# Input products from 32 rows in four row groups, and experts in loading order through five equal ring buffers with the first round written out

## The edit

The masked copies of the input matrices go: `bd` holds two plain copies, and each product reads only 32 rows of them and of `uT`, in row group n % 4, into its own bank; the eight products of a group are ordered real first, then imaginary. The five weight buffers are one ring, k % 5, and experts load in the order 0 to 31, five ahead of the round. The first round is written out on every engine instead of being a loop over groups of four experts; in it GpSimd's indirect DMAs read their indices straight from the lists. Later rounds are a plain loop with no overlap of experts. SyncE waits for the scatters itself before it reads the rows back.

```diff
-RING = 4
-
-STEPS = 4
+RING = 5
+
+AGAIN = 4
 
 
 ROWS = 4
@@ -142,37 +142,37 @@
 
 
 
-    def __init__(self, k, i=0):
-        self.e = i * STEPS + k
+    def __init__(self, k, r=0, i=0):
+        self.e = i * AGAIN + k
         self.buf = k % 2
-        self.rows, self.turn = k % ROWS, i * (STEPS // ROWS) + k // ROWS
-        self.slot, self.lap = k % RING, i * (STEPS // RING) + k // RING
-        if k == NE - 1:
-            self.slot = RING
-
-    def loaded(self, r, n):
-
-        return n if self.slot == RING else (r * LAPS[self.slot] + self.lap + 1) * n
-
-
-LAPS = [len(range(s, NE - 1, RING)) for s in range(RING)]
-
-
-def experts(eng, first, count, step):
-
-
-
-    whole = count // STEPS
-
-    def steps(i):
-        for k in range(first, first + STEPS):
+        self.rows, self.turn = k % ROWS, i + k // ROWS
+        if isinstance(r, int):
+            self.slot, self.loads = k % RING, k // RING + 1
+        else:
+            self.slot, self.loads = k, LAPS[k] + (r - 1) * (NE // AGAIN) + i + 1
+
+    def loaded(self, n):
+
+        return self.loads * n
+
+
+LAPS = [len(range(s, NE, RING)) for s in range(RING)]
+
+
+def experts(eng, r, step):
+
+
+
+
+    if isinstance(r, int):
+        for k in range(NE):
+            step(k, 0)
+        return
+    for k in range(AGAIN):
+        step(k, 0)
+    with eng.Fori(1, NE // AGAIN) as i:
+        for k in range(AGAIN):
             step(k, i)
-
-    steps(0)
-    with eng.Fori(1, whole) as i:
-        steps(i)
-    for k in range(first + STEPS * whole, first + count):
-        step(k, 0)
...
-        bd4 = [r[:, 0:2048].rearrange("p (j c) -> p j c", j=4) for r in (QT, KT)]
+        bd = [r[:, 0:512] for r in (QT, KT)]
...
-            return [f"bu{2 * (4 * m + j) + a}" for j in range(4) for a in range(2)]
+            return [f"bu{2 * (4 * m + j) + a}" for a in range(2) for j in range(4)]
...
-            done = r * NE + (e - (RING - 1) if RING <= k < NE - 1 else 0)
+            if isinstance(r, int):
+                done = max(0, e - (RING - 1))
+            else:
+                done = r * NE + (0 if isinstance(i, int) else e - (AGAIN - 1))
             need(sp, "gate_up_done", done)
...
-            load_expert(sp, 0, NE - 1)
+            load_expert(sp, 0, 4)
...
-            def round_(r):
+            written = sp.alloc_register("rows_written")
+            sp.reg_add(written, 16 * NE // ROWS, 0)
+            sp.wait_ge(S("list_rows_written"), 16 * 6)
+            load_lists(0)
+            for k in range(RING, NE):
+                load_expert(sp, 0, k)
+
+            def later(r):
+                sp.wait_ge(S("lists_ready"), r)
                 load_lists(r)
-                experts(sp, RING, NE - 1 - RING, lambda k, i: load_expert(sp, r, k, i))
-
-            sp.wait_ge(S("list_rows_written"), 16 * 6)
-            round_(0)
-
-            def later(r):
-                for k in range(RING):
-                    load_expert(sp, r, k)
-                round_(r)
+                experts(sp, r, lambda k, i: load_expert(sp, r, k, i))
+                sp.reg_add(written, written, 16 * NE // ROWS)
 
             more_rounds(sp, later)
-
-            sp.wait_ge(S("pool_steps"), 3 + ROWS)
+            written = sp.snap(written, min_val=16 * NE // ROWS, max_val=ROUNDS * 16 * NE // ROWS)
+            for a in range(ROWS):
+                sp.wait_ge(S(f"scattered{a}"), written)
...
             def gather(r, k, i=0):
-                ex = Expert(k, i)
+                ex = Expert(k, r, i)
                 e, s = ex.e, ex.rows
                 need(pool, "x_T", r * NE + e - (ROWS - 1))
-                pool.tensor_copy(gsi[:, s:s + 1], gall[:, column_of(r, e)]).then_inc(S("gather_index"), 1)
-                pool.wait_ge(S("gather_index"), r * NE + e + 1)
-                last = limit(pool, 2 * T - 1, r * NE + e)
+                index = gall[:, k:k + 1]
+                if not isinstance(r, int):
+                    index = gsi[:, s:s + 1]
+                    pool.tensor_copy(index, gall[:, column_of(r, e)]).then_inc(S("gather_index"), 1)
+                    pool.wait_ge(S("gather_index"), (r - 1) * NE + e + 1)
                 pool.indirect_dma_start(out=Xg[s], out_offset=None, in_=xs_halves,
-                                        in_offset=bass.IndirectOffsetOnAxis(ap=gsi[:, s:s + 1], axis=0),
-                                        bounds_check=last, oob_is_err=False).then_inc(S(f"tokens{s}"), 16)
+                                        in_offset=bass.IndirectOffsetOnAxis(ap=index, axis=0),
+                                        bounds_check=limit(pool, 2 * T - 1, r * NE + e), oob_is_err=False).then_inc(S(f"tokens{s}"), 16)
 
             def scatter(r, k, i=0):
-                ex = Expert(k, i)
+                ex = Expert(k, r, i)
                 e, s = ex.e, ex.rows
                 pool.wait_ge(S("y_copied"), r * NE + e + 1)
 
                 need(pool, f"scattered{s}", (r * (NE // ROWS) + ex.turn) * 16)
-                pool.tensor_copy(ssi[:, s:s + 1], sall[:, column_of(r, e)]).then_inc(S("scatter_index"), 1)
-                pool.wait_ge(S("scatter_index"), r * NE + e + 1)
-                last = limit(pool, 4 * T - 1, r * NE + e)
-                pool.indirect_dma_start(out=y2_halves, out_offset=bass.IndirectOffsetOnAxis(ap=ssi[:, s:s + 1], axis=0),
-                                        in_=Yo[s], in_offset=None, bounds_check=last, oob_is_err=False).then_inc(S(f"scattered{s}"), 16)
-
-            def round_(r):
+                index = sall[:, k:k + 1]
+                if not isinstance(r, int):
+                    index = ssi[:, s:s + 1]
+                    pool.tensor_copy(index, sall[:, column_of(r, e)]).then_inc(S("scatter_index"), 1)
+                    pool.wait_ge(S("scatter_index"), (r - 1) * NE + e + 1)
+                pool.indirect_dma_start(out=y2_halves, out_offset=bass.IndirectOffsetOnAxis(ap=index, axis=0),
+                                        in_=Yo[s], in_offset=None, bounds_check=limit(pool, 4 * T - 1, r * NE + e),
+                                        oob_is_err=False).then_inc(S(f"scattered{s}"), 16)
+
+            pool.wait_ge(S("lists_ready"), 1)
+            for k in range(AHEAD):
+                gather(0, k)
+            for k in range(NE):
+                if k + AHEAD < NE:
+                    gather(0, k + AHEAD)
+                scatter(0, k)
+
+            def later(r):
                 pool.wait_ge(S("lists_ready"), r + 1)
-                for k in range(AHEAD):
-                    gather(r, k)
 
                 def step(k, i):
-                    gather(r, k + AHEAD, i)
+                    gather(r, k, i)
                     scatter(r, k, i)
 
-                experts(pool, 0, NE - AHEAD, step)
-                for k in range(NE - AHEAD, NE):
-                    scatter(r, k)
-                for s in range(ROWS):
-                    pool.wait_ge(S(f"scattered{s}"), (r + 1) * (16 * NE // ROWS))
-
-            round_(0)
-            more_rounds(pool, round_)
-            pool.memset(small[0:1, 150:151], 0.0).then_inc(S("pool_steps"), 1)
+                experts(pool, r, step)
+
+            more_rounds(pool, later)
...
-            def round_(r):
-                xT(r, 0)
-                gate_up(r, 0)
-                xT(r, 1)
-                h_T(r, 0)
-
+            xT(0, 0)
+            for k in range(NE):
+                gate_up(0, k)
+                if k + 1 < NE:
+                    xT(0, k + 1)
+                if k:
+                    down(0, k - 1)
+                h_T(0, k)
+            down(0, NE - 1)
+
+            def later(r):
                 def step(k, i):
+                    xT(r, k, i)
                     gate_up(r, k, i)
-                    xT(r, k + 1, i)
-                    down(r, k - 1, i)
                     h_T(r, k, i)
-
-                experts(pe, 1, NE - 2, step)
-                gate_up(r, NE - 1)
-                down(r, NE - 2)
-                h_T(r, NE - 1)
-                down(r, NE - 1)
-
-            round_(0)
-            more_rounds(pe, round_)
+                    down(r, k, i)
+
+                experts(pe, r, step)
+
+            more_rounds(pe, later)
...
-            def round_(r):
-                x_copy(r, 0)
-                tanh_(r, 0)
-                x_copy(r, 1)
-
+            x_copy(0, 0)
+            for k in range(NE):
+                tanh_(0, k)
+                if k + 1 < NE:
+                    x_copy(0, k + 1)
+                if k:
+                    y_copy(0, k - 1)
+            y_copy(0, NE - 1)
+
+            def later(r):
                 def step(k, i):
+                    x_copy(r, k, i)
                     tanh_(r, k, i)
-                    x_copy(r, k + 1, i)
-                    y_copy(r, k - 1, i)
-
-                experts(act, 1, NE - 2, step)
-                tanh_(r, NE - 1)
-                y_copy(r, NE - 2)
-                y_copy(r, NE - 1)
-
-            round_(0)
```

(46 more changed lines are left out.)

## The computation

```python
def s5_mixer(u, ...):
    # u: 512 channels = 32 groups x 16; 64 states in each group, complex
    bu_re = einsum('btgc,gpc->btgp', u, b_re)
    bu_im = einsum('btgc,gpc->btgp', u, b_im)
    ...            # scan over the states, y = C h + D u, gelu, gate

def hier_moe(x, p):
    ...            # group and top 2 experts of each token, weights -> gate (t, 32)
    hg = jnp.einsum('td,edf->tef', xs, p['w_gate'])     # 32 x 1024 x 256
    hu = jnp.einsum('td,edf->tef', xs, p['w_up'])
    h = jax.nn.silu(hg) * hu * gate[:, :, None]
    return jnp.einsum('tef,efd->td', h, p['w_down'])    # 32 x 256 x 1024

y = h + hier_moe(rms_norm(h, norm2_g))
```

## Baseline

| | before |
|---|---|
| time, median of 3 runs | 841.54 us (835.53 to 842.48) |
| the profiled execution: its time, its span | 835.33 us, 833.5 us |
| PE busy | 632.1 us (76%) |
| DVE busy | 381.0 us (46%) |
| ACT busy | 278.2 us (33%) |
| POOL busy | 228.5 us (27%) |
| weight transfers of the experts | 32 x 3 of 1024 KB |

### Its profile

How to read it: one execution, slowest core, us unless ns; L and a number is a source line. 1 busy time by engine, 2 the same in 40 slices (tenths; PEclk the granted TensorE clock), 3 DMA queues, 4 the chain that set the end, 5 groups by cost and what they waited for, 6 DMA issues and landing times.

```text
span 833.5 us, 9543 instructions
## 1 busy us (share of the span) xinstructions
PE 632.1 (76%) x3312; PEld 392.7 (47%) x3312; DVE 381.0 (46%) x677; ACT 278.2 (33%) x525; POOL 228.5 (27%) x246
## 2 busy tenths in 40 slices
PE   3978578797877979697658998339989787879760
PEld 3646264454644545354436645225545444545420
DVE  3235465787869696887857234401111111111103
ACT  4133627645464655646324112012221111111110
POOL 1300004445535254624200000143332233223110
PEclk9999889988979798989879899559999999999985
DMA  8800001010202020131101754419999999999705
GB/s 306 241 0 11 0 1 63 1 57 8 64 0 64 1 63 25 39 133 69 51 1 40 303 198 167 152 24 361 403 405 407 405 406 404 402 402 398 297 25 190
DMA packets 50892, 137.27 MB, mean 165 GB/s; under 512 B 16154, under 2 KB 17460, under 8 KB 50836
## 3 DMA queue, kind: packets, MB, share of 16 engines
q1 hardware_dynamic: 42468, 121.00, 38.0%
q0 software_dynamic: 8384, 15.77, 5.8%
HBM read 136.89 MB, written 11.54 MB: 178 GB/s over the span
## 4 chain that ended last, share of the span: by engine, by line
PE 33%; DVE 23%; DMA 13%; SPq 12%; ACT 10%; issue 7%; POOL 2%; POOLq 0%; DVEq 0%; ACTq 0%
DMA region_ssm_then_ring<-in_w_up 7%; SPq L865 7%; PE bank L1209 6%; DVE region_qT L648 4%; PE bank L1096 4%; SPq L868 3%; PE bank L443 3%; DVE region_qT L615 3%; PE bank L1229 2%; DMA region_cache_then_prompt<-in_w_up 2%; PE bank L1722 2%; ACT region_loop L501 2%; PE bank L1703 2%; DVE region_kT L584 2%; PE bank L1691 2%
## 5 line engine op out<-in xcount | busy, mean ns | idle before, releaser
L443 PE MATMUL bank<-w_uk,region_loop 128*128 128x512 f32 x256 | 157.9, 702 | 37.6 <-ACT region_loop L501 37.6
L1209 PE MATMUL bank<-region_ssm_then_ring,on_projection_then_w_out 128*64 128x256 f32 x768 | 96.5, 408 | 29.8 <-DMA region_ssm_then_ring<-in_w_up 28.9
L648 DVE TENSOR_REDUCE region_qT<-region_loop 128x8 f32<-128x512 f32 x128 | 86.4, 677 | 55.2 <-ACT region_loop L501 55.1
L501 ACT ACTIVATE region_loop<-bank 128x512 f32<-128x512 f32 x128 | 75.3, 591 | 89.1 <-PE bank L443 68.6
L1209 PEld LDWEIGHTS bank<-region_ssm_then_ring,on_projection_then_w_out 128*64 128x64 f32 x768 | 64.7, 147 | 55.1 <-issue 32.4
L444 PEld LDWEIGHTS bank<-region_w_uq,region_loop 128*128 128x128 f32 x256 | 54.7, 214 | 73.0 <-issue 73.0
L1545 DVE SCALAR_TENSOR_TENSOR on_projection_then_w_out<-on_projection_then_w_out,bank 128x128 f32<-128x128 f32 x32 | 9.2, 288 | 167.3 <-ACT on_projection_then_w_out L1328 167.3
L443 PEld LDWEIGHTS bank<-w_uk,region_loop 128*128 128x128 f32 x256 | 46.3, 213 | 45.6 <-ACT region_loop L501 40.0
L1328 ACT ACTIVATE on_projection_then_w_out<-bank 128x128 f32<-128x128 f32 x32 | 8.9, 277 | 148.5 <-PE bank L1209 148.5
L392 POOL TENSOR_TENSOR region_ssm_then_ring<-region_ssm_then_ring 128x640 f32<-128x640 f32 x8 | 12.3, 1533 | 154.0 <-ACT region_ssm_then_ring L516 154.0
L1229 PE MATMUL bank<-region_ssm_then_ring,on_projection_then_w_out 128*64 128x512 f32 x192 | 46.4, 604 | 0.0
(11 more groups left out here) (363 smaller groups left out, 1188.7 us busy)
## 6 DMA issues: line engine op xcount, KB each, us to landing
region_ssm_then_ring<-in_w_gate SPq DMA_DIRECT2D x24, 1024.0 KB, 13.2
region_ssm_then_ring<-in_w_up SPq DMA_DIRECT2D x24, 1024.0 KB, 19.9
region_ssm_then_ring<-in_w_down SPq DMA_DIRECT2D x24, 1024.0 KB, 19.4
region_cache_then_prompt<-in_w_gate SPq DMA_DIRECT2D x7, 1024.0 KB, 13.0
region_cache_then_prompt<-in_w_up SPq DMA_DIRECT2D x7, 1024.0 KB, 19.4
region_loop<-in_w_down SPq DMA_DIRECT2D x7, 1024.0 KB, 19.6
on_projection_then_w_out<-in_w_out SPq DMA_DIRECT2D x1, 4096.0 KB, 12.7
region_ssm_then_ring<-in_w_in SPq DMA_DIRECT2D x2, 1856.0 KB, 9.5
```

The source lines that it names most:

```text
L443: pe.matmul(ps[n % 2][:, :], lat, w_uk[:, :], start=True, stop=True).then_inc(S("keys_made"), 1)
L501: act.activation(sq[n % 2], ps[n % 2][:, :], ACT.Square, scale=QK ** -0.5).then_inc(S("squared"), 1)
L648: ve.tensor_reduce(n2[:, c:c + H], v3(sq[n % 2], H), AX, ALU.add).then_inc(S("summed"), 1)
L1209: ins = pe.matmul(o, XgT[s][:, c:c + SLOTS], w[:, d, :, g * P:(g + 1) * P], start=(d == 0), stop=(d == KD - 1))
```

## Timing with the edit

The kernel now needs 3.0% less time.

| | before | after |
|---|---|---|
| time, median | 841.78 us (835.53 to 842.48, 4 runs) | 815.56 us (812.11 to 815.92, 4 runs) |
| ratio of after to before | | 0.9695, 95% interval 0.9642 to 0.9748 |
| the profiled execution: time, span | 835.33, 833.5 us | 815.29, 813.5 us |
| PE, DVE busy | 632.1, 381.0 us | 624.9, 375.7 us |

The medians differ by 26.2 us, the two profiled executions by 20.0: the one of before lies near the low end of all runs of that kernel in this study (833.63 to 843.75 us). What follows about places is read from the traces, what is said about worth from ratios with their intervals.

The account below looks back on a forecast made before the run. VectorE and TensorE bound the prologue, weight transfers at some 405 GB/s the expert round. Prologue 11.5 us plus end 14 make 25.5, from 841.54 to 816; with 1 us slippage, 817 us, range 808 to 827.

Parts of the forecast that it names:

- Fewer copies of the input matrices: Prologue: two plain copies on VectorE replace eight masked ones, and the six fewer copies save about 4.0 us.
- Products side by side in four row groups, until the evictions bound them: Prologue: 32-row input products run together until VectorE's evictions bound them; 2 us less in the first eight, 5.5 in the rest.
- The stretch of transfers does not change: Middle of the expert round: later loads still wait for the same TensorE steps, bytes and loads unchanged; no change.
- One expert less behind the last landing: End of the round: expert 31's gate and up products, a down product and its transpose move before the landing; 6.3 us.
- SyncE waits for the scatters itself: End of the round: GpSimd's skipped rounds no longer lie between the last scatter's landing and the read-back; 5.8 us.
- Index copies, 1 us at each end of the round: Expert round, both ends: doing without GpSimd's index copies saves about 1 us at each.
- The way to a slower kernel: Written-out round: more instruction fetches behind saturated weight transfers; three TensorE stalls of some 19.9 us end at about 877 us.

## Afterwards

### Why the prediction was right

The prediction was 817 us, made of 11.5 us in the prologue and 14 at the end of the expert round, and the kernel takes 815.56 us. The main cause is what it named: two separate gains on the critical path. Measured apart, the new prologue in the kernel before gives 13.5 us (825.81 against 839.3 us, ratio 0.9866, interval 0.9815 to 0.9916), and the new expert round with the old prologue 10.4 us (829.06 against 839.42, ratio 0.989, interval 0.9856 to 0.9923).

- **Fewer copies of the input matrices.** The prediction took 4.0 us from six copies less. The copies end 4.3 us earlier (55.8 against 60.1 us). Right.
- **Products side by side in four row groups, until the evictions bound them.** (An eviction is a copy of a product out of its PSUM bank.) 7.5 us were forecast on top of the copies; the loop over the sequences starts 12.9 us earlier in all, so 8.6 us. The first eight products, forecast to give 2 us, gave 3.5; the last 24, forecast to give 5.5, went from 12.92 to 7.20 us. That it is the row groups, not the 32 rows, was shown by putting all products in one row group (the products of the other rows left out), with which the kernel took 836.03 us: one product then took 1.08 us at 1.2 GHz, against 0.30 us in four row groups at the same clock. "TensorEngine Tiling (Array Packing)" of the Trainium skill, in its section on tiling modes, has different tiles execute in parallel, and this trace agrees; by its overview 32 rows in four groups could bring up to 4x, and 3.6x was measured in the stretch where the clock was equal. That the evictions then bound the products is half right: VectorE's wait for products fell from 9.5 to 1.9 us, but until 66 us the last 24 products ran at 1.2 GHz, with VectorE waiting for them, and VectorE copied back to back only from 67.14 us on, for the last eight of its copies. That the stretch came out near the forecast is partly luck, as the prediction had no term for the clock. The same page of the Trainium skill says, in its section on performance considerations, that PSUM copies may become the bottleneck; the last 2.6 us of this stretch fit it.
- **The stretch of transfers does not change.** Right: 240.2 us before and 240.7 after from the first gather to the last landing. With expert 31 fetched ahead again and four buffers it was 241.6 us, so it isn't the fifth ring buffer that helps.
- **One expert less behind the last landing.** 6.3 us were forecast, and the lead grows from 10.3 to 16.8 us there, 6.4 us. Putting expert 31 last again brought exactly that back in the trace (14.4 against 8.0 us from the last landing to the end of the last down product), and the kernel took 818.53 us, a ratio to the kernel before of 0.9765 in place of 0.9695; the intervals of the two ratios overlap, so the trace carries this reading.
- **SyncE waits for the scatters itself.** 5.8 us were forecast, 5.9 came. But the reason was only half of it. With GpSimd as messenger again, in the changed kernel (819.5 us), its pass over the skipped rounds took 3.0 us. The other 2.9 us would have gone without the new signal, by the new form of the rounds: one gap of 2.49 us at the first skipped round is 0.12 us there, and with the old rounds and the new prologue it was 2.51. Later rounds are shorter code in the new form, which would explain it, but that was not tested alone. "Runtime: NRT & Kernel Launch" of the Trainium skill, in the section on instruction fetch mechanics, has a taken branch to a target outside the window that is held stall for a fetch; that would suit a gap that is there only when the code jumped over is long, and no run here separates the fetch from other causes.
- **Index copies, 1 us at each end of the round: this step failed.** GpSimd no longer copies the row indices ahead of each gather and scatter, and the prediction counted the copies' time as saved. With them put back the kernel took 811.82 us, ratio 0.9675 (0.9642 to 0.9708), no slower than the changed kernel's 0.9695. Without the copy, GpSimd spends the same time ahead of the indirect DMA (0.81 us of issue in place of the copy's 0.19 and 0.50 us behind it), and the scatter starts 1.07 us after its data is ready, against 1.01; from the first list write to the first gather it is 12.7 us without and 12.9 with the copies.
- **Not foreseen: some is given back.** The lead of 12.9 us at the start of the loop is 10.7 us at its end. TensorE's clock is lower at the start of the loop in the trace of the changed kernel, 0.78 against 0.92, and the loop is 2.2 us longer (below). In this pair of traces the last scatter and the read-back also took 1.3 us longer each to land; the scatter's landing varied from 2.3 to 5.7 us over the kernels of this study with no pattern that held, so its cause stays open.
- **The way to a slower kernel**, instruction fetches that stall the written-out round, did not come: one expert takes 6.41 us on TensorE while its weights are there, before (568.64 to 575.05) and after (551.43 to 557.84).

The closeness of 817 and 815.56 us is partly luck. The missed 2 us of index copies and the 2.2 us given back were made up by the 1.4 us that the prologue gave beyond its 11.5, and by where the runs happened to fall: the medians differ by 26.2 us, the traces by 20.0, and the two gains measured apart add up to 23.9. Runs of the kernel before spread over 10 us, and what makes that spread was not tested.

### What to carry to other kernels

Where a transfer-bound round ends, count what TensorE still has to do after the last landing: work whose data came long ago belongs in front of it, and a deeper ring changes nothing if the plateau is already full. Many small products with a short contraction can go side by side in separate row groups, but the bank copies behind them must keep up, and they should not be left in one row group. Signal the next stage from the engine that has nothing left to skip, and don't take a small copy off an engine before seeing whether the time behind it is its own or the next instruction's.

### What the runs showed of the hardware

TensorE can be busy throughout and still be granted 1.2 GHz. With all 32-row products in one row group the granted clock was 0.50 from 60 to about 94 us, with TensorE busy for all of the 30 us from 64 on, and it rose to 1.00 at about 94 us, behind the first few of the 128-row products that followed from 90.67 us on. With 128-row products, equally busy, the clock in the same place was 1.00 before the change. With 32-row products in four row groups it was 0.50 from 62.4 to 66 us too, but 1.00 from 67.1 us on. By the estimate that the last 24 of these products would take half of their 25.89 us at 2.4 GHz, this clock, not the serial order, was 13 of the 22.5 us by which the loop started later than in the changed kernel (130.86 against 108.36 us).

How the loop went with the clock in its first 22 us, over the kernels' traces. "First products" is the time from the loop's start to GpSimd's first products behind a scan (L403):

| kernel | loop starts, us | granted clock, first 22 us | first products after, us | first list write, us | length, us |
|---|---|---|---|---|---|
| before | 121.28 | 0.92 | 27.6 | 537.71 | 416.4 |
| all products in one row group | 130.86 | 0.92 | 27.6 | 547.14 | 416.3 |
| new end, old prologue | 123.84 | 0.84 | 28.7 | 539.87 | 416.0 |
| expert 31 last again | 108.77 | 0.84 | 28.6 | 524.73 | 416.0 |
| new prologue alone | 108.15 | 0.79 | 29.9 | 526.51 | 418.4 |
| after | 108.36 | 0.78 | 30.0 | 527.01 | 418.7 |
| index copies back | 108.56 | 0.77 | 30.1 | 527.41 | 418.9 |
| GpSimd signals again | 108.38 | 0.66 | 31.8 | 528.80 | 420.4 |

The row of the kernel after, as the view by stretches has it (in its trace the first products start at 138.35 us, before the change at 148.84):

```profile
108.40:130.40 22.00, 17.89 (x60) 0.78 0.07 20
```

The lower the clock there, the later the first products, without exception in these eight traces. For the loop as a whole the step is coarser: 416.0 to 416.4 us at 0.84 and 0.92, 418.4 to 420.4 at 0.79 and less. Ahead of the loop TensorE mostly waits for others (5.8 us busy of the 17 us from 83 to 100 us in the changed kernel, at a clock of 0.70), but so it does in the kernel before (2.9 us busy of the 10 from 100 to 110 us, at 0.50). That the short prologue causes the low clock is not shown: with expert 31 last again the kernel has the short prologue too, and its trace had 0.84 and gave nothing back in the loop. What sets the clock there stays open.
